# Landing and preparing x in two pieces at the head of an eight-core transformer kernel

### What does this kernel compute?

```python
def rms_norm(x, g):
    xf = x.astype(jnp.float32)
    y = xf * lax.rsqrt(jnp.mean(xf * xf, axis=-1, keepdims=True) + EPS)
    return (y * g.astype(jnp.float32)).astype(x.dtype)

def parallel_mixer(xn, w_in, ...):          # xn = rms_norm(x, norm_mix_g)
    proj = xn @ w_in
    fq, fk, fv, ff, gq, gk, gv, glr, gr = jnp.split(proj, _split_points(), axis=-1)
    fq = rms_norm(fq.reshape(B, S, FOX_HEADS, FOX_HEAD_DIM), fox_q_norm_g)
    fk = rms_norm(fk.reshape(B, S, FOX_HEADS, FOX_HEAD_DIM), fox_k_norm_g)
    ...
    return jnp.concatenate([fox_out, gla_out], axis=-1) @ w_out
...
x = first_block(...)    # mixer, attention to mem, MLP
return second_block(...)  # convolution, gated FFN, banded attention, gated FFN, final norm
```

### Which lines change?

x comes as two arrays, `x_window` (the last 224 columns) and `x_past` (the first 288), each in two transfers of four chunks; the second goes out behind weight tile 1 and the constants. Only the first 140 columns of `vectors` are loaded at first, the convolution's taps later. GpSimd's nine small loads (biases, masks, selectors; 974 KB together) wait until x has landed. The squares are made by instructions of four chunks and added in a tree of three steps, for the window and for the past apart; the scale `rstd` likewise comes in two pieces. The window's statistic stands after tile 0 in TensorE's list, the past's after tile 4, and the norms of the queries' heads come one output later. The diff:

```diff
@@ -146,7 +146,7 @@
 HALF0 = {"x_q": 0, "mlp_up0": 8, "mlp_down0": 24, "mlp_up1": 32, "mlp_down1": 48, "ffn_up0": 56}
 
 
-OPERANDS = [("x", 8), ("gla", 4), ("x_q", 8), ("mlp", 8), ("hidden0", 16), ("hidden1", 16),
+OPERANDS = [("x", 16), ("gla", 4), ("x_q", 8), ("mlp", 8), ("hidden0", 16), ("hidden1", 16),
             ("conv", 8), ("conv_ln", 8), ("ffn0", 8), ("ffn_hidden0", FFN_OUT), ("band_kv", 8)]
 OP0 = {}
 _at = 0
@@ -155,7 +155,7 @@
     _at += _c
 
 
-SUMS = ["x", "x_q", "mlp", "conv", "ffn0", "band"]
+SUMS = ["x_q", "mlp", "conv", "ffn0", "band"]
 SS0 = {n: KC * i for i, n in enumerate(SUMS)}
 
 
@@ -385,6 +385,8 @@
         gk_raw, _ = place("gk_raw", [P, 2, CTX], F32, o + 4 * 2 * WIN)
         a2 = area(area2, AREA - 4 * CTX)
         a2("bias_making", [P, 3 * P + 3 * P + B_HEADS + 3 * P])
+        x_sq, o = place("x_sq", [P, KC, CTX], F32, area2 + 4 * (3 * 3 * P + B_HEADS))
+        assert o + 4 * KC * CTX <= area2 + AREA
         fv = a2("fv", [P, TB, FOX_W])
         sel_r = a2("sel_r", [P, FOX_HEADS, P], F32R)
         gate_r = a2("gate_r", [P, CTX], F32R)
@@ -533,7 +535,11 @@
         hot_in = sem("hot_in")
         mask_in = sem("mask_in")
         sel_in = sem("sel_in")
-        x_in = [sem(f"x_in{i}") for i in range(KC)]
+        window_in = [sem(f"window_in{i}") for i in range(2)]
+        past_in = [sem(f"past_in{i}") for i in range(2)]
+        taps_in = sem("taps_in")
+        x_square = sem("x_square")
+        x_summed = sem("x_summed")
         mem_in = sem("mem_in")
         bias_out = sem("bias_out")
         bias_in = sem("bias_in")
@@ -636,17 +642,21 @@
                         sp.wait_ge(tile_used, LATE)
                     sp.dma_start(raw_tile(t), A["weights"][t]).then_inc(raw_in[raw_slot(t)], 16)
 
-            x_f = A["x_f"].rearrange("(c p) n -> p c n", p=P)
             load_tiles(0, 1)
-            sp.dma_start(vec[:], A["vectors"]).then_inc(vec_in, 16)
-
-            for c in range(KC):
-                sp.dma_start(h[:, c, :], x_f[:, c, :]).then_inc(x_in[c], 16)
+            small = VCOL["conv_taps"]
+            sp.dma_start(vec[:, 0:small], A["vectors"][:, 0:small]).then_inc(vec_in, 16)
+            for i in range(2):
+                cs = slice(4 * i, 4 * i + 4)
+                sp.dma_start(h[:, cs, W0:CTX], A["x_window"][:, cs, :]).then_inc(window_in[i], 16)
             load_tiles(1, 2)
             sp.dma_start(cst[:], A["shape_cst"]).then_inc(cst_in, 16)
+            for i in range(2):
+                cs = slice(4 * i, 4 * i + 4)
+                sp.dma_start(h[:, cs, 0:W0], A["x_past"][:, cs, :]).then_inc(past_in[i], 16)
             load_tiles(2, TILE0["mem_k"])
 
             sp.wait_ge(operand_lo, OP0["gla"] + 4)
+            sp.dma_start(vec[:, small:], A["vectors"][:, small:]).then_inc(taps_in, 16)
             sp.dma_start(mem_f[:], A["mem_f"].rearrange("(c p) n -> p c n", p=P)).then_inc(mem_in, 16)
             load_tiles(TILE0["mem_k"], TILE0["end"])
             y_f = out.rearrange("(c p) n -> p c n", p=P)
@@ -803,7 +813,7 @@
                 if name == "mem":
 
                     pe.wait_ge(mem_summed, 3)
-                    pe.wait_ge(rstd_ready, 3)
+                    pe.wait_ge(rstd_ready, 4)
                     sums = mk[:, 0, :]
                 else:
                     pe.wait_ge(square_added, SS0[name] + KC)
@@ -824,12 +834,25 @@
                 ins.then_inc(head_stat, 1)
 
 
+            def x_stat(step, c0, n):
+
+                pe.wait_ge(x_summed, step)
+                return mm(ps[:, 6, c0:n], c_("ones1024"), ssum[:, c0:n], start=True, stop=True)
+
             def fox_between(j):
 
-                if j == 2:
+                if j == 0:
                     pe.wait_ge(cst_in, 16)
-                    stat("x", n=CTX, tokens=TB)
-                for s in {3: (0, 1), 4: (2, 3)}.get(j, (j - 1,) if j > 4 else ()):
+                    x_stat(3, W0, CTX).then_inc(stat_ready, 1)
+                if j == 3:
+                    pe.wait_ge(operand_lo, OP0["x"] + 2 * KC)
+                if j == 4:
+                    pe.wait_ge(rstd_ready, 1)
+                    pe.wait_ge(x_summed, 6)
+                    for b in range(TB):
+                        mm(ps[:, 7, b:b + 1], ssum[:, b * P:(b + 1) * P], c_("ones1024", 1), start=True, stop=True)
+                    x_stat(6, 0, W0).then_inc(stat_ready, 1)
+                for s in {4: (0, 1), 5: (2, 3), 6: (4, 5), 7: (6,)}.get(j, ()):
                     norm_stat(s, "head64", [s], fox_columns(s)[1])
 
             outputs("fox_qk", a_hi, a_lo, fox_columns, ready=OP0["x"], between=fox_between)
@@ -1222,12 +1245,12 @@
 
             stats = [0]
 
-            def stat_rstd(n=WIN, tokens=0, bank=6, to=rstd, rows=P, power=-0.5):
+            def stat_rstd(n=WIN, tokens=0, bank=6, to=rstd, rows=P, power=-0.5, c0=0):
                 stats[0] += 1
                 act.wait_ge(stat_ready, stats[0])
                 if tokens:
                     ln_exp(rstd_tok[0:rows, 0:tokens], ps[0:rows, 7, 0:tokens], rstd_ready, rows=rows)
-                ln_exp(to[:, 0:n], ps[:, bank, 0:n], rstd_ready, power=power)
+                ln_exp(to[:, c0:n], ps[:, bank, c0:n], rstd_ready, power=power)
 
             squares = [0]
 
@@ -1296,13 +1319,26 @@
             exp_and_ln()
             split_hi(0)
             act.wait_ge(vec_ready, 1)
-            for c in range(KC):
-                act.wait_ge(x_in[c], 16)
-                A_(a_hi[:, c, :], h[:, c, :], ACT.Copy, scale=v_("norm_mix_g", c)).then_inc(operand_hi, 1)
-            for c in range(KC):
-                if c % 4 == 0:
-                    split_hi(1 + c // 4)
-                chunk_square(h[:, c, :], CTX)
+
+            def x_hi(chunks, c0, n, landed):
+                for c in chunks:
+                    if c % 4 == 0:
+                        act.wait_ge(landed[c // 4], 16)
+                    A_(a_hi[:, c, c0:n], h[:, c, c0:n], ACT.Copy, scale=v_("norm_mix_g", c)).then_inc(operand_hi, 1)
+
+            def x_squares(c0, n):
+                for i in range(2):
+                    A_(x_sq[:, 4 * i:4 * i + 4, c0:n], h[:, 4 * i:4 * i + 4, c0:n], ACT.Square).then_inc(x_square, 1)
+
+            x_hi(range(KC), W0, CTX, window_in)
+            split_hi(1)
+            x_squares(W0, CTX)
+            split_hi(2)
+            split_hi(3)
+            x_hi(range(4), 0, W0, past_in)
+            stat_rstd(n=CTX, c0=W0)
+            x_hi(range(4, KC), 0, W0, past_in)
+            x_squares(0, W0)
             act.wait_ge(cst_in, 16)
             A_(ident_r[:], ident, ACT.Copy).then_inc(consts_ready, 1)
             A_(causal_r[:], c_("causal"), ACT.Copy).then_inc(consts_ready, 1)
@@ -1315,9 +1351,10 @@
                     norm(s0 + i, width(i * per))
 
                 for j in range(8):
-                    split_hi(t0 + j + HI_AHEAD)
-                    if j == 0 and name == "fox_qk":
-                        stat_rstd(n=CTX, tokens=TB)
+                    if j >= 1 or name != "fox_qk":
+                        split_hi(t0 + j + HI_AHEAD)
+                    if j == 3 and name == "fox_qk":
+                        stat_rstd(n=W0, tokens=TB)
                     if j == 0 and name == "mem_k":
                         stat_rstd(n=MEM, tokens=2, to=rstd_mem)
                     if per == 2 and j >= 4 and j % 2 == 0:
@@ -1332,11 +1369,9 @@
 
                         act.wait_ge(head_stat, s0 + j - 1)
                     head_square(k0 + j, dst(j), width(j))
-                    if per == 1:
-                        if j >= 1:
-                            norm_of(j - 1)
-                if per == 2:
-                    norm_of(2)
+                    if per == 1 and j >= 2:
+                        norm_of(j - 2)
+                norm_of(8 // per - 2)
                 norm_of(8 // per - 1)
 
             def norm(s, n, bank=None):
@@ -1607,6 +1642,8 @@
         @block.gpsimd
         def _(pool):
             dma = nc.gpsimd.dma_start
+
+            pool.wait_ge(past_in[1], 16)
             dma(rel[:], A["rel_bias_2"]).then_inc(hot_in, 16)
             dma(hot[:], A["shape_hot"]).then_inc(hot_in, 16)
             dma(outside[:], A["shape_outside"]).then_inc(hot_in, 16)
@@ -1738,12 +1775,26 @@
                 .then_inc(vec_ready, 1)
             dve.wait_ge(vec_ready, 1)
             split_lo(0)
-            for c in range(KC):
-                chunk_lo(a_lo[:, c, :], a_hi[:, c, :], h[:, c, :], v_("norm_mix_g", c), OP0["x"] + c)
-            for c in range(KC):
-                if c % 4 == 0:
-                    split_lo(1 + c // 4)
-                add_square(CTX, fresh=c == 0)
+
+            def x_lo(first, c0, n):
+                for c in range(KC):
+                    chunk_lo(a_lo[:, c, c0:n], a_hi[:, c, c0:n], h[:, c, c0:n], v_("norm_mix_g", c), OP0["x"] + first + c)
+
+            def x_sums(first, c0, n):
+
+                dve.wait_ge(x_square, first // 3 * 2 + 2)
+                for i, left in enumerate((4, 2, 1)):
+                    if i:
```

(33 more changed lines are left out.)

### What does the profiler show before the change?

The page is one execution under the profiler, slowest core; times in us unless marked ns, Lnnn a source line. Parts: engine busy times, 40 slices in busy tenths (PEclk is TensorE's granted clock), DMA queues, the critical chain, the costliest instruction groups (busy, mean ns, idle before and its releaser), DMA issues. The chain is left out here.

```text
span 925.7 us, 14816 instructions; the slowest of 8 cores (918.2 to 925.7 us)
## 1 busy us (share of the span) xinstructions
PE 868.6 (94%) x5928; PEld 736.1 (80%) x5928; DVE 555.7 (60%) x987; ACT 448.2 (48%) x816; POOL 10.6 (1%) x17
## 2 busy tenths in 40 slices
PE   3899999989899989999999999987999999989997
PEld 2777777879789789999999988776999999644443
DVE  3545555648766578999888744287777777340001
ACT  4652333437555546654665633476666655132221
POOL 2000100000000000000000000000000000000000
PEclk9999998969999999999999999988999999959999
DMA  8525711315365226776677633119997777579993
GB/s 240 195 92 131 132 46 46 103 35 185 114 207 173 96 88 181 211 218 212 203 218 211 184 125 109 47 46 301 344 316 233 230 241 236 178 265 286 340 325 129
DMA packets 48579, 168.29 MB, mean 182 GB/s; under 512 B 6352, under 2 KB 7584, under 8 KB 48512
## 3 DMA queue, kind: packets, MB, share of 16 engines
q1 hardware_dynamic: 47456, 164.00, 55.8%
q0 software_dynamic: 1056, 3.36, 2.6%
HBM read 165.50 MB, written 1.84 MB: 181 GB/s over the span
## 5 line engine op out<-in xcount | busy, mean ns | idle before, releaser
L1643 DVE TENSOR_TENSOR w_lo<-raw,w_hi 128x1024 fp32r<-128x1024 f32 x177 | 215.0, 1221 | 23.9 <-ACT w_hi L1216 22.0
L1216 ACT ACTIVATE w_hi<-raw 128x1024 fp32r<-128x1024 f32 x177 | 184.6, 1050 | 71.8 <-PE ps L742 38.4
L681 PE MATMUL ps<-h_x,w_hi 128*128 128x448 f32 (+1 forms) x624 | 195.8, 378 | 5.2 <-DVE h_x L2072 3.8
L683 PE MATMUL ps<-h_x,w_lo 128*128 128x224 f32 (+1 forms) x624 | 164.0, 263 | 0.0
L681 PEld LDWEIGHTS ps<-h_x,w_hi 128*128 128x128 f32 x624 | 119.3, 191 | 13.7 <-issue 4.0
L683 PEld LDWEIGHTS ps<-h_x,w_lo 128*128 128x128 f32 x624 | 121.7, 195 | 0.0
L681 PE MATMUL ps<-mid_x,w_hi 128*128 128x384 f32 x352 | 103.4, 367 | 2.2 <-DVE mid_x L2089 2.2
L673 PE MATMUL ps<-a_x,w_hi 128*128 128x224 f32 (+1 forms) x264 | 86.5, 328 | 19.7 <-DVE a_x L1676 15.0
L681 PE MATMUL ps<-a_x,w_hi 128*128 128x448 f32 x320 | 101.2, 376 | 0.0
L683 PE MATMUL ps<-mid_x,w_lo 128*128 128x192 f32 x352 | 89.0, 253 | 0.0
L683 PE MATMUL ps<-a_x,w_lo 128*128 128x224 f32 x320 | 84.2, 263 | 0.0
(11 more groups left out here) (305 smaller groups left out, 1351.0 us busy)
## 6 DMA issues: line engine op xcount, KB each, us to landing
raw<-in_weights SPq DMA_DIRECT2D x195, 512.0 KB, 4.5
raw_more<-in_weights SPq DMA_DIRECT2D x56, 512.0 KB, 9.1
raw_last<-in_weights SPq DMA_DIRECT2D x30, 512.0 KB, 12.0
raw_token<-in_weights SPq DMA_DIRECT2D x24, 512.0 KB, 10.7
h<-in_x_f SPq DMA_DIRECT2D x8, 256.0 KB, 8.6
band_bias<-bias_rows POOLq DMA_DIRECT2D x1, 1536.0 KB, 18.6
mem_f<-in_mem_f SPq DMA_DIRECT2D x1, 1024.0 KB, 7.5
bias<-band_bias POOLq DMA_DIRECT2D x2, 384.0 KB, 5.7
```

The lines of the kernel that those rows point to most:

```text
L681: mm(ps[:, o % 4, 0:2 * n].rearrange("p (a n) -> p a n", a=2), w_hi[:, t % RING, s], both(k), start=first, stop=False, skip_group_check=True)
L683: return mm(ps[:, o % 4, 0:n], w_lo[:, t % RING, s], x_hi[:, k, c0:c0 + n], start=False, stop=last, skip_group_check=True)
L1216: A_(w_hi[:, t % RING, :], raw_tile(t), ACT.Copy).then_inc(w_hi_ready, 1)
L1643: V.tensor_tensor(w_lo[:, t % RING, :], raw_tile(t), f32(w_hi[:, t % RING, :]), ALU.subtract)\
```

### How fast was the old version?

| what | before |
|---|---|
| median of 3 runs | 930.52 us (927.39 to 931.8) |
| the profiled execution's own time | 927.45 us |
| its span, slowest core | 925.7 us |
| PE busy (span) | 868.6 us (94%) |
| DVE busy | 555.7 us (60%) |
| ACT busy | 448.2 us (48%) |
| mean granted clock of TensorE, the cores | 0.954 to 0.962 |
| HBM traffic over the span | 181 GB/s |

### Did it help?

New time over old: 1.0068, so slower.

The changed kernel took 936.28 us (median of 6 runs, 934.02 to 948.66) beside 930.44 us for the kernel before, measured with it: a ratio of 1.0068 with a 95% interval of [1.0052, 1.0084]. It is slower by about 0.7%, or 6 us. The forecast was 923.8 us, with a range of 920.5 to 928.0.

A forecast was written before the change was run, and what follows sets the result against it. The prediction took transfers to bound TensorE at the kernel's head. An earlier tile 1 saved 7.4 us, less 0.7 us for tile 5's held-up split: 930.5 - 6.7 = 923.8 us, range 920.5 to 928.0.

The forecast's parts named there:

- transfers bound the start: Kernel head: TensorE waits 14.5 us for x and 3.2 us for a split weight tile before 75 us; DMA 99% busy.
- tile 1 would begin near 16.2 us: First stage: TensorE begins tile 1 near 16.2 us instead of 23.60, once the window's statistic is done.
- The way there: Before tile 1: tile 0 ends near 13, squares until 13.4, VectorE's tree until 15.4, statistic takes 0.6 to 0.8 us.
- The landings of 8.8 and 10.5 us: Head transfers: window landed near 8.8 us, tile 1 near 10.5, at some 270 GB/s after a start of about 2.5 us.
- the 7.4: Start of tile 1: 7.4 us saved on TensorE's path, from 23.60 - 16.2.
- the late loads would help: Head transfers: most of GpSimd's 974 KB no longer precedes tile 1's end, leaving about 2.0 MB ahead of it.
- I expect most of it to reach the end: After the head: most of the 7.4 us saved lasts, since the rest is 94% TensorE and loads follow its progress.
- only 0.7 us: After tile 4: 0.7 us deducted because the past's statistic and the queries' norms hold up tile 5's split.
- the way to no gain: Tiles 2 to 5: slow window pieces, postponed loads delay past and tile 4; 5 us stalls, about 929; within 0.5%: 0.21.

### Why was the prediction wrong?

The main cause of the slower time: the change puts the splits of weight tiles 4 and 5 late in the lists of ScalarE and VectorE. Tile 4's splits stand behind the preparation of x's past. Tile 5's low split stands behind the first head norm, whose sum of squares the change moved behind tile 4 in TensorE's list. On the slowest core TensorE therefore waits 5.0 us ahead of tile 4 and 2.5 us ahead of tile 5, and behind each wait it works for some microseconds at a granted clock of 0.50, which is 1.2 GHz. That gives back all of the gain at the start and more. With the low split of tile 5 alone put ahead of the head norm, the kernel took 931.97 us against 937.70 us for the changed kernel beside it; with both splits put first it took 930.23 us, a ratio to the kernel before of 0.9983 [0.9945, 1.0021] where the changed kernel had 1.0068 [1.0052, 1.0084].

- The forecast said that transfers bound the start and that tile 1 would begin near 16.2 us instead of 23.60. It began at 16.48. The way there held in the main: TensorE stood 1.9 us for the window's sum of squares, as foreseen. Smaller steps were off and partly cancelled, so that the near hit is in part luck: tile 0's matmuls ended at about 14.1, not 13; the sum of squares was ready at 16.0, not 15.4; the statistic took 0.3 us, not 0.6 to 0.8. The landings of 8.8 and 10.5 us were also put higher than their own sum gives (1,478 and 1,990 KB at 270 GB/s behind 2.5 us are about 8 and 10). Over the 8 cores the median gain there was 5.1 us, less than the 7.4 that I took from one core.
- It held that the late loads would help. They did: the kernel before with only these loads postponed took 927.34 us against 930.57 us, a ratio of 0.9949 [0.9916, 0.9982]. It even began tile 1 at 17.4 us (median of the cores), as early as the whole change (17.5); so landing the window first bought no earlier tile 1 on top, and brought the later waits.
- The step that failed was "I expect most of it to reach the end". The forecast took off only 0.7 us, for the past's statistic and the queries' norms holding up tile 5's split, and nothing for a wait ahead of tile 4 or for the clock. What the 0.7 us stood for measured 7.0 us more than before on the slowest core: 1.7 for the statistics, 2.5 for the wait, 2.8 for the clock behind it. The gain was 5.8 us at the start of tile 4, nothing at tile 5, and a loss of 2.7 us at tile 6 (medians of the cores). On the slowest core, tile 4 took 7.8 us (32.90 to 40.69) where it took 5.6 before (39.47 to 45.09): 2.2 us for the clock. The statistics behind it took 1.7 us more, a move of work that had stood earlier. The wait ahead of tile 5 took 2.5, and tile 5 another 2.8, 8.9 from start to start instead of 6.1. Together that is 9.2 us, which turned a lead of 6.6 on that core into 2.6 behind. The rows of the slowest core before, for tiles 4 to 6:

```profile
39.47 0.50 PE L673 MATMUL ps<-a_x,w_hi 128*128 128x512 f32 x1 [1.73 <-DVE w_lo L1643]
...
45.09 0.92 PE L822 MATMUL ps<-sq,cst 128*128 128x224 f32 x4
45.68 0.55 PE L673 MATMUL ps<-a_x,w_hi 128*128 128x512 f32 x1
```

- The wait ahead of tile 4 stood in the forecast only as the way to no gain, at 5 us for all new stalls together; this one alone was 5.0 (2.7 to 5.2 over the cores). It had two parents. ScalarE stood 6.06 us for tile 2, which landed behind the constants and the past; and the past's scaling, its squares and its tree stood ahead of tile 4's split. With the past's transfers put behind tiles 2 and 3, tile 4 started at 28.6 instead of 32.8; with its split put ahead of the squares, at 28.3 (medians of the cores).
- The forecast did not see that TensorE would be through with tiles 2 and 3 so soon. The trace of before had it: its matmuls of 224 columns start 0.21 us apart up to 28.2 us and 0.11 us apart from then on. At the second pace a tile takes 2.7 us, not the 5 of tile 1. An earlier start brought the fast pace earlier (on the slowest core tiles 2 and 3 had it throughout), and with it the moment at which the next tile was missed.
- The clock was no term of the sum at all. Before, the slowest core waited at most 1.7 us for a split and its clock did not fall between 28.2 and 75 us; 2 of 8 cores fell to 1.2 GHz once, for 3.4 us. After, 6 of 8 cores fell between 16.8 and 18.4 us, behind the wait for the window's sum of squares, 7 of 8 between 30 and 35 us, and 6 of them again near 45 us. With matmuls that serve nothing put into the waits, no core fell between tile 1 and tile 7, tile 5 started at 41.9 instead of 45.4 and tile 6 at 48.0 instead of 53.9. The kernel took 933.07 us, a ratio to the kernel before of 1.0042 [1.0007, 1.0077], which is not clear of the changed kernel's 1.0068; its median core ended 0.9 us later than before, the changed kernel's 5.2. The Trainium skill, in "TensorE: Matmul & The Clock Gate" (section "The HAM clock gate (the "warmup" mystery)"), says that "the default state is throttled, and activity releases the throttle". This case's traces agree, with 0.43 us from one matmul of 512 columns to the next behind a wait, and 0.23 us later in the same tile.
- One term was not tried: the head norms come one output later, and beside holding up tile 5's split this gives TensorE a new wait of 1.9 us near the end of the stage. From tile 6 to tile 8 the changed kernel took 16.6 us, the kernel before 14.5, and with both splits first it was still 16.3.

What stays open: the measured times follow the head only in part. With both splits first, tile 8 came 7.4 us sooner than before, but the time was 930.23 us with a ratio of 0.9983 [0.9945, 1.0021], no better than the 927.34 us of the kernel before with the late loads alone, whose tile 8 came 3.8 us later. The median core followed the head better. Averaged over the executions that the ratios use, it ended 5.2 us later than before with the whole change, 4.9 sooner with both splits first, 4.8 sooner with the late loads alone, 0.3 later with the past's transfers behind tiles 2 and 3, and at the same time as before with tile 5's split alone moved. The time is that of the slowest of 8 cores, and the clock in the 850 us behind the head differs from core to core: in the changed kernel's profiled execution the last 26.7 us of the slowest core had a granted clock of 0.80, in that of before the last 25.7 us had 0.94. Only cores 4 and 5, its two slowest, had a granted level of 0.81 there. Why they and no others is open.

### What carries over to other kernels?

When a start is made earlier, follow every in-order list to the next thing that the busiest engine needs, and put what it needs (here the next weight tile's split) ahead of work that is needed later (squares, norms of finished outputs). Follow the other direction too: here VectorE stood 10.8 us for a sum of squares that had been moved behind tile 4 in TensorE's list, and the next split stood behind it. Price a new wait of TensorE as the wait and what the clock takes behind it: on the slowest core here a wait of 5.0 us cost 7.2, and one of 2.5 cost 5.3. Read the pace of TensorE from the starts of its matmuls at both ends of the stretch, since slack that was read at the slow pace may not be there at the fast one.

### What did the runs show of the hardware?

Behind the wait of 2.5 us ahead of tile 5, TensorE's clock was at 1.2 GHz on 6 of 8 cores; the same wait on cores 2 and 3 of the changed kernel left it at 2.4 GHz, and on core 3 tile 5 took 6.2 us from start to start against 8.9 on core 5. So 8 cores with one program part by some microseconds within one stage. The clock fell behind a shorter wait as well: 1.94 us ahead of tile 1 on core 5. These are the windows of core 3:

```profile
31.50:37.10 5.60, 5.58 (x26) 4.66 (x26) 0.22 (x1) 0.00 (x0) 0.00 (x0) 1.00 0.80 292
37.10:41.90 4.80, 2.26 (x16) 1.81 (x14) 1.66 (x3) 2.78 (x7) 0.00 (x0) 1.00 0.02 7
41.90:48.00 6.10, 6.10 (x27) 5.14 (x28) 2.42 (x4) 2.43 (x6) 0.00 (x0) 1.00 0.54 170
```

The granted clock of a window can mislead at the start of a run: the changed kernel's window 9.10:16.40 says 1.00, but its matmuls of 224 columns start 0.21 us apart up to 13.7 us, the pace that they also have where the granted clock is 0.50 (17.2 to 20.4 us), and 0.11 us apart right after. The spacing of the matmuls is the safer reading.

Matmuls that serve nothing, put where TensorE would have waited, kept its clock up: with 20 of 512 columns ahead of tile 4 (4.83 us on core 5) and fewer at three other waits, no core fell to 1.2 GHz between tile 1 and tile 7, and tile 8 came 6.1 us sooner than with the waits left idle. That this makes the whole kernel faster is seen in the median core (0.9 us over the kernel before instead of 5.2), but not clear of noise in the time of the slowest.
